# Start of a four-layer trunk kernel: small vectors in two parts, tokens ahead of the second modulation chunk, norm sums of layer 0 ahead of the third

## What was changed

The 30 vectors become 6 (`c_ctx`, `c`, norm gains, modulation bias, conv weights and bias), counted by `vec_in`, and 24, counted by the new `vec_late`; `a_out_g` goes from ScalarE's queue to SyncE's. `c_ctx` and `c` are ScalarE's first issues and lie in a block of their own. SyncE issues the tokens before the second modulation chunk. The late vectors are turned after the second fold part, and behind them come the norm's squares, sums and square roots of layer 0; its reciprocal runs on VectorE in the middle of the fold. The copy of the state vector `n0` moves behind the fold.

```diff
-VECTORS = 30
+VECTORS = 6
+VECTORS_LATE = 24
@@ plan
-            phases += mod(0, 0) + folds[0] + folds[1] + mod(0, 1) + folds[2] + mod(0, 2) + folds[3]
-            phases += mod(0, 3) + folds[4]
-        phases += [("norm", l, 0, 2)]
+            phases += mod(0, 0) + folds[0] + folds[1] + mod(0, 1) + folds[2] + late + [("norm", l, 0, 2)]
+            phases += mod(0, 2) + folds[3] + mod(0, 3) + folds[4]
+        else:
+            phases += [("norm", l, 0, 2)]
@@ sync
-            for n in range(2):
-                mod_chunk(0, n)
+            mod_chunk(0, 0)
             for n in range(NT):
                 src = i["x_prompt"][0] if n == 0 else i["x_sample"][0, (n - 1) * P:n * P]
                 sp.dma_start(XIN[n], src).then_inc(x_in, 16)
+            mod_chunk(0, 1)
             sp.wait_ge(const_dve, 1)
-            rows(sp, V_SKIP, i["a_skip"])
...
+            rows(sp, V_OG, i["a_out_g"], vec_late)
+            rows(sp, V_SKIP, i["a_skip"], vec_late)
...
@@ tensor
             pe.wait_ge(vec_in, 16 * VECTORS)
             transposes(tile("vec", 0, 0), [(lambda ps, n=n: ps[:, n * P:(n + 1) * P], vrow[:, n * P:(n + 1) * P])
-                                           for n in range(4)])
-
-            transposes(tile("vec", 0, 1), [(lambda ps: ps[:, 0:P], vrow[:, 2 * P:3 * P])])
+                                           for n in range(2)])
+
+            transposes(tile("vec", 0, 1), [(lambda ps: ps[:, 0:2 * KD], vrow[0:2 * KD, 4 * P:5 * P])])
...
+            def late_vectors():
+
+                pe.wait_ge(vec_late, 16 * VECTORS_LATE)
+                for n in range(2):
+                    transposes(tile("late", 0, n), [(lambda ps: ps[:, 0:P], vrow[:, (2 + n) * P:(3 + n) * P])])
...
                         fold(0, h)
+                        if h == 1:
+                            late_vectors()
+                            norm(0)
                         if h < AH - 1:
                             mod_part(0, h + 1)
-                norm(l)
+                else:
+                    norm(l)
@@ scalar
+            rows(act, V_CTX, i["c_ctx"])
+            rows(act, V_C, i["c"])
             rows(act, V_NORM, i["norm_g"])
             rows(act, V_BMOD, i["b_mod"])
             rows(act, V_CW, i["a_conv_w"])
             rows(act, V_CB, i["a_conv_b"])
-            rows(act, V_OG, i["a_out_g"])
-            rows(act, V_CTX, i["c_ctx"])
-            rows(act, V_C, i["c"])
...
-                    for n in range(1, 4):
+                    mod_part(0, 1)
+                    for n in range(2):
+                        move(tile("late", 0, n), vec[:, seg((2 + n) * P, P)], lambda ps: ps[:, 0:P])
+                    norm(0)
+                    for n in range(2, 4):
                         mod_part(0, n)
-                norm(l)
+                else:
+                    norm(l)
+                norm_scale(l)
@@ vector
+            def inverse(l):
                 for n in range(2):
                     moved(dve, tile("norm", l, n))
+                link(nc.vector.reciprocal(mix[:, 0:W], rstd[:, :]))
...
                 for n in range(12):
+                    if n == 6 and l == 0:
+                        inverse(0)
...
                 ins.then_inc(gfold_ready, 1)
+                if l == 0:
+                    for n in range(2):
+                        moved(dve, tile("late", 0, n))
+                n0 = vec[:, seg(V_N0 + 32 * A_BEFORE[l], 32)].rearrange("p (d n) -> p n d", d=2)
+                nc.vector.tensor_copy(n0q.rearrange("p (n x d) -> p n x d", x=16, d=2),
+                                      n0.unsqueeze(2).to_broadcast([P, AH * HT, 16, 2])).then_inc(n0_ready, 1)
```

More of the change, by code:

```diff
@@ L70, in plan @@
     phases = [("vec", 0, 0, 2), ("load", 0, 0, 6)]
+    late = [("late", 0, 0, 2)]
     def mod(l, *parts):
@@ L173, in trunk @@
         V_CW, V_CB = P, P + 96
-        V_OG, V_SKIP, V_BOG, V_CTX, V_C, V_BA, V_QG, V_KG = (2 * P + x for x in (0, 32, 64, 72, 80, 88, 96, 97))
+        V_OG, V_SKIP, V_BOG, V_BA, V_QG, V_KG = (2 * P + x for x in (0, 32, 64, 88, 96, 97))
         V_N0 = 3 * P
+        V_CTX, V_C = 4 * P, 4 * P + KD
         def v3(t, n, w=W):
@@ L221, in trunk @@
         gsel = kw[1][:, TC:TC + P]
-        vrow = cst[0][:, 0:4 * P]
+        vrow = cst[0][:, 0:5 * P]
         r_ig, r_x, r_t = (t[0:64, 0:TC] for t in (pm[0], pm[1], fl[0]))
@@ L298, in trunk @@
         vec_in, x_in = sem("vec_in"), sem("x_in")
+        vec_late = sem("vec_late")
         late_in = sem("late_in")
@@ L420, in trunk, with rows @@
         block = ctx.enter_context(nc.Block())
-        def rows(eng, r0, w):
+        def rows(eng, r0, w, landed=vec_in):
             n = 1
@@ L429, in rows @@
             eng.dma_start(vrow[r:r + n // P, b * P:(b + 1) * P], flat.rearrange("(r c) -> r c", c=P)
-                          ).then_inc(vec_in, 16)
+                          ).then_inc(landed, 16)
         @block.sync
@@ L472, in _ @@
                 sp.dma_start(XIN[n], src).then_inc(x_in, 16)
+            mod_chunk(0, 1)
             sp.wait_ge(const_dve, 1)
-            rows(sp, V_SKIP, i["a_skip"])
-            rows(sp, V_BOG, i["b_out_g"])
-            rows(sp, V_BA, i["b_b_a"])
+            rows(sp, V_OG, i["a_out_g"], vec_late)
+            rows(sp, V_SKIP, i["a_skip"], vec_late)
+            rows(sp, V_BOG, i["b_out_g"], vec_late)
+            rows(sp, V_BA, i["b_b_a"], vec_late)
             for g in range(G):
@@ L480, in _ @@
                                  i["state_mlstm_n"].rearrange("a j d h (g k p) -> g k (a j d h) p", g=G, k=HT)[g, k]
-                                 ).then_inc(vec_in, 16)
+                                 ).then_inc(vec_late, 16)
             for r0, g in ((V_QG, i["c_q_g"]), (V_KG, i["c_k_g"])):
                 for half in range(2):
-                    sp.dma_start(vrow[r0 - 2 * P:r0 - 2 * P + 1, seg(2 * P + half * CDH, CDH)], g).then_inc(vec_in, 16)
+                    sp.dma_start(vrow[r0 - 2 * P:r0 - 2 * P + 1, seg(2 * P + half * CDH, CDH)], g).then_inc(vec_late, 16)
             for l, kind in enumerate(KINDS):
@@ L1076, in _ @@
                                   allow_slow_non_contiguous=True).then_inc(late_in, 16)
-            move(tile("vec", 0, 0), vec[:, :])
+            move(tile("vec", 0, 0), vec[:, 0:2 * P], lambda ps: ps[:, 0:2 * P])
             move(tile("vec", 0, 1), sc.rearrange("p (k r) -> p r k", r=QR)[:, 0:2, :],
-                 lambda ps: ps[:, V_CTX - 2 * P:V_CTX - 2 * P + 16].rearrange("p (r k) -> p r k", r=2), ACT.Silu)
+                 lambda ps: ps[:, 0:2 * KD].rearrange("p (r k) -> p r k", r=2), ACT.Silu)
             for n in range(2 * NT):
@@ L1122, in norm, with norm_scale @@
                     move(tile("norm", l, n), rstd[:, c0:c1], lambda ps: ps[:, 0:c1 - c0], ACT.Sqrt, bias=eps[:, 0:1])
+            def norm_scale(l):
                 act.wait_ge(mod_ready, l + 1)
@@ L1412, in mod_vectors, with norm @@
                     ALU.add, ALU.mult).then_inc(mod_ready, 1)
-            def norm(l):
+            def inverse(l):
                 for n in range(2):
                     moved(dve, tile("norm", l, n))
+                link(nc.vector.reciprocal(mix[:, 0:W], rstd[:, :]))
+            def norm(l):
+                if l:
+                    inverse(l)
                 inv = mix[:, 0:W]
-                link(nc.vector.reciprocal(inv, rstd[:, :]))
                 dve.wait_ge(mod_ready, l + 1)
@@ L1469, in prepare @@
                     moved(dve, tile("fold", l, t))
-                n0 = vec[:, seg(V_N0 + 32 * A_BEFORE[l], 32)].rearrange("p (d n) -> p n d", d=2)
-                nc.vector.tensor_copy(n0q.rearrange("p (n x d) -> p n x d", x=16, d=2),
-                                      n0.unsqueeze(2).to_broadcast([P, AH * HT, 16, 2])).then_inc(n0_ready, 1)
                 w5 = wt4.rearrange("p (m o f) -> p m f o", m=3, o=4)
                 for n in range(12):
+                    if n == 6 and l == 0:
+                        inverse(0)
                     x, m = divmod(n, 3)
```

## The computation

```python
def _rmsnorm(x, g):
    xf = x.astype(F32)
    y = xf * lax.rsqrt(jnp.mean(xf * xf, axis=-1, keepdims=True) + EPS)
    return (y * g.astype(F32)).astype(x.dtype)

def _modulate(x, g, mod):
    shift, scale, gate = jnp.split(mod, 3, axis=-1)
    return _rmsnorm(x, g) * (1 + scale) + shift, gate
...
    for l in range(DEPTH):
        kind, j = l % N_MIXERS, l // N_MIXERS
        mod_p = (scc @ w_mod[l] + b_mod[l])[None, None, :]     # scc = silu(c_ctx)
        mod_s = (sc @ w_mod[l] + b_mod[l])[:, None, :]         # sc = silu(c)
        hp, gp = _modulate(yp, norm_g[l], mod_p)
        hs, gs = _modulate(ys, norm_g[l], mod_s)
        if kind == 0:
            pa = (a_w_in[j], a_conv_w[j], a_conv_b[j], a_wq[j], ..., a_out_g[j], a_skip[j], a_w_out[j])
            op, Cf, nf, mf = _mlstm_mixer(hp, zC, zn, zm, *pa)
            os_, _, _, _ = _mlstm_mixer(hs, state_mlstm_C[:, j], state_mlstm_n[:, j], state_mlstm_m[:, j], *pa)
        ...
        yp = yp + gp * op
        ys = ys + gs * os_
```

## The kernel as it stood

| | us |
|---|---|
| median of three runs | 1717.45 |
| profiled execution, its own time | 1717.04 |
| its span | 1715.3 |
| TensorE matmul busy | 1541.5 (90%) |
| VectorE busy | 590.9 (34%) |
| ScalarE busy | 453.4 (26%) |
| mean granted TensorE clock | 0.957 of full speed |

### Profiler output for the unedited kernel

How to read it: one execution, slowest core, us unless ns; L and a number is a source line. 1 busy time by engine, 2 the same in 40 slices (tenths; PEclk the granted TensorE clock), 3 DMA queues, 4 the chain that set the end, 5 groups by cost and what they waited for, 6 DMA issues and landing times.

```text
span 1715.3 us, 16218 instructions
## 1 busy us (share of the span) xinstructions
PE 1541.5 (90%) x6277; PEld 884.2 (52%) x6277; DVE 590.9 (34%) x1006; ACT 453.4 (26%) x816; POOL 157.5 (9%) x158
## 2 busy tenths in 40 slices
PE   3898998999989899967889999788799997999898
PEld 2454554444545544556555545555455554454455
DVE  0432003555520203276420055461523105556500
ACT  2301225333400113352211112452200225434100
POOL 1000001101100000053026100000100001111000
PEclk9999999999989999988999999899899998999999
DMA  6424224444532221254036323352213342332220
GB/s 198 150 98 156 89 98 115 132 164 134 144 98 99 78 98 49 98 204 165 0 123 154 111 79 110 111 197 95 64 49 101 110 102 79 87 86 76 97 96 39
DMA packets 97891, 185.97 MB, mean 108 GB/s; under 512 B 6144, under 2 KB 22880, under 8 KB 97824
## 3 DMA queue, kind: packets, MB, share of 16 engines
q1 hardware_dynamic: 88568, 158.41, 28.9%
q0 software_dynamic: 8640, 26.46, 4.8%
q10 hardware_dynamic: 616, 0.16, 0.1%
HBM read 164.47 MB, written 20.54 MB: 108 GB/s over the span
## 4 chain that ended last, share of the span: by engine, by line
PE 81%; DVE 9%; ACT 4%; issue 2%; SPq 1%; DMA 1%; DVEq 0%; ACTq 0%
PE acc L543 65%; PE mix L543 15%; PE acc L608 1%; DMA ring<-in_w_mod 1%; DVE dx L1678 1%; DVE rd L1579 1%; DVE fqk L1714 1%; PE mix L980 1%; DVE mix L1418 1%; DVE hT L1609 1%; SPq L479 1%; ACT ak L1134 1%; ACT cp L1343 0%; DVE rstd L1725 0%; DVE xc L1617 0%
## 5 line engine op out<-in xcount | busy, mean ns | idle before, releaser
L543 PE MATMUL acc<-hT,ring 128*128 128x385 f32 x1664 | 551.1, 493 | 15.8 <-DVE hT L1425 14.4
L543 PEld LDWEIGHTS acc<-hT,ring 128*128 128x128 f32 x1664 | 318.9, 192 | 245.9 <-issue 25.0
L543 PE MATMUL acc<-z,ring 128*128 128x385 f32 x512 | 170.7, 495 | 2.8 <-DVE xc L1617 1.8
L543 PEld LDWEIGHTS acc<-z,ring 128*128 128x128 f32 x512 | 98.5, 193 | 74.6 <-issue 8.4
L543 PE MATMUL mix<-ring,qs 128*128 128x512 f32 x256 | 112.5, 597 | 7.8 <-DVE qs L1581 7.8
L1437 DVE SCALAR_TENSOR_TENSOR y<-acc,modv,y 128x128 f32 x64 | 23.4, 413 | 233.5 <-PE acc L543 233.5
L543 PEld LDWEIGHTS mix<-ring,qs 128*128 128x128 f32 x256 | 48.3, 191 | 73.4 <-issue 73.4
L543 PE MATMUL acc<-ring,hT 128*128 128x512 f32 x192 | 84.9, 604 | 0.0
L1525 DVE SCALAR_TENSOR_TENSOR pm<-pm,fl 64x384 f32<-64x384 f32 x2 | 1.1, 552 | 181.9 <-ACT fl L1208 181.9
L543 PEld LDWEIGHTS acc<-ring,hT 128*128 128x128 f32 x192 | 37.1, 194 | 47.6 <-issue 47.6
L543 PE MATMUL acc<-vtok,kw 128*128 128x512 f32 x128 | 61.1, 617 | 0.0
(11 more groups left out here) (301 smaller groups left out, 1906.4 us busy)
## 6 DMA issues: line engine op xcount, KB each, us to landing
ring<-in_w_mod SPq DMA_DIRECT2D x48, 1024.0 KB, 7.3
ring<-in_a_w_in SPq DMA_DIRECT2D x32, 1024.0 KB, 7.4
ring<-in_state_mlstm_C SPq DMA_DIRECT2D x64, 256.0 KB, 7.1
out_new_C<-cst POOLq DMA_DIRECT2D x32, 512.0 KB, 3.3
ring<-in_a_w_out SPq DMA_DIRECT2D x16, 1024.0 KB, 7.9
ring<-in_c_w_in SPq DMA_DIRECT2D x16, 1024.0 KB, 7.2
ring<-in_b_w_in SPq DMA_DIRECT2D x12, 1024.0 KB, 6.5
ring<-in_b_w_out SPq DMA_DIRECT2D x4, 1024.0 KB, 6.3
```

What stands on the lines that cost most here:

```text
L543: return nc.tensor.matmul(out, lhsT=lhsT, rhs=rhs, start=start, stop=stop)
```

## Timing with the edit

Change in run time: -0.63%.

The changed kernel takes 1705.89 us (median of five runs, 1703.53 to 1711.04) against 1717.45 us before: a ratio of 0.9937 with a 95% interval of 0.9923 to 0.9951, so 8.4 to 13.2 us less.

What follows compares the result with a forecast made beforehand. The prediction took TensorE to set the pace from its first matmul up to the layer's projection and beyond. 11.9 us from the earlier start and about 1 us from the norm made 13: 1717.4 - 13 = 1704 us, range 1698 to 1711.

Steps and rivals of the forecast that it cites:

- Sizing the start by bytes: Kernel start: tokens bind; 2.1 MB chunk, 0.7 MB small transfers, 1.57 MB tokens; 4.4 MB moved at about 16.3 us; 11.9 us gained.
- the forecast of 22.2 us: First modulation row: starts near 22.2 instead of 34.1 us, 5.9 us after the first token transpose.
- The strongest way to the other side: Start: shared engines land vectors or tokens at 22.5 us; 4 us left, 2 to 3 lost; about 1716 us; no separate chance.
- The norm's move: Layer 0: 5.5 us of norm sums and the 2.57 us reciprocal go ahead of the third modulation chunk; net about 1 us.
- 4.8 us of wait that goes: TensorE's wait behind the norm sums at their old place, 71.92 - 67.13 us, mostly goes.
- 3.5 us that stay: Between last fold and projection: folds, bias and scaling on VectorE still stand there, about 3.5 us.
- 1 us of new waits: Norm's new place: TensorE waits about 1 us for squares and square roots.
- the sums would cost TensorE the same at the new place: Ahead of the third modulation chunk: the 5.5 us of norm sums cost TensorE the same as before.

## Review

### Why the prediction was right

The prediction was 1704 us, 1698 to 1711, 13 us less than before; the kernel took 1705.9 us, 8.4 to 13.2 us less.

**Main cause: TensorE starts about 12 us earlier, because its first transposes wait for six small vectors and the tokens instead of thirty vectors behind both big chunks.** The wait of 26.3 us became 14.2 us for the vectors and 1.8 us for the tokens, and the first modulation row moved from 34.11 to 22.36 us. With this start alone, and the norm in its old place, the kernel took 1706.95 us against 1717.15; with the tokens still first but all vectors waited for again it took 1717.24 us. What held the last vector back was not bytes alone: in the kernel before, SyncE issued its last twenty rows one by one from 11.6 to 23.0 us, about 0.6 us each, and the wait ended when the last of them had landed. Whether issuing these rows faster would have done as well as the split was not tried.

**Sizing the start by bytes: right.** The step was to count what is left ahead of the tokens (one chunk of 2.1 MB, 0.7 MB of small transfers, 1.57 MB of tokens) and to read from the old trace when that much had moved: 16.3 us. The tokens were transposed from 16.89 us on, the vectors from 14.22 us (12 to 14 had been estimated), and the row began 0.2 us behind the forecast of 22.2 us. That this is closer than the tokens' 0.6 us is luck: from the first token transpose to the row took 5.5 us, where 5.9 had been forecast.

**Both halves are needed.** With the tokens back behind the second chunk the row began at 27.89 us and the time was 1711.16 us, so about half of the gain. With the tokens first but thirty vectors waited for, the gain was gone. The strongest way to the other side was that the queues share the engines, so that vectors or tokens still land with the second chunk at 22.5 us; in the change it did not happen. Its price was too high for tokens that land late: it left 4 us of the start and a time of about 1716 us, but with the tokens at 22.4 us the row still came 6.2 us earlier than before.

**The norm's move, put at 1 us of gain: not clear of noise, and one of its terms was wrong.** The sum itself does not come out: 4.8 us of wait that goes, less 3.5 us that stay, less 1 us of new waits, are 0.3 us and not 1. What it left out is the 1.2 us in which TensorE stood idle ahead of the sums at their old place, which go too. The waits were sized well: the one between the last fold and the projection was forecast at 3.5 us and is 3.75, the new ones for squares and square roots at 1 us and are 0.87 + 0.43 us. All in all TensorE's idle time around the norm fell from 1.19 + 4.79 to 0.87 + 0.43 + 3.75 us, by 0.9 us.

The step that failed is that the sums would cost TensorE the same at the new place: they take 7.16 us instead of 5.49, at a granted clock of 0.76 instead of 1.00. In the four traces that have the sums at the new place they take 6.93 to 7.16 us, in the two that have them at the old place 5.49. On the spot the 1.7 us are more than the 0.9 us that the waits gave. TensorE had been waiting for VectorE and ScalarE just before: 1.36 us of work in the 3 us ahead of the sums. That the low clock there follows from those waits was not tried, and that the whole span pays for it is not shown, since the lower level held for 150.5 us in all both before and after. In time the move gave 1717.85 us against 1717.15 with the old start (a ratio of 1.0004, 0.9993 to 1.0015), and 1705.89 against 1706.95 us with the early one: 0.7 us lost and 1.1 us gained, neither clear of noise.

**The clock's early loss was made up later in this pair of executions.** At the projection only 6.9 us of the gain were left, because an early stretch at half clock was longer in this execution (0.53 over 11 us) than before (0.50 over 3.4 us), and because of the sums. But between 150 and 500 us the kernel before lost 5.1 us more than the changed one, so that the difference grew back to 12 us and stayed. The length of the early stretch follows neither part of the change: it was also long with the old start and the norm moved (0.52 over 10.6 us), and short, some 3.4 us, with the norm moved and either the tokens put back or all vectors waited for. One execution of each kernel was traced, so whether the length changes between executions of one kernel is not shown. A gain read at 65 us from this pair of traces alone would have been 5 us too small.

### What to carry to other kernels

Before the first matmul, look at what its wait counts: a semaphore that counts every small transfer starts the kernel when the last and least urgent one lands. Split it by first use, and put what is used first ahead of the next big chunk on the same queue. Here the bytes that remained ahead, at the rate of the old trace, gave the tokens' arrival to 0.6 us. When work is moved to another place to save a wait, price the work itself there too: here the sums took 1.7 us longer where 0.9 us of waits were saved.

### What the runs showed of the hardware

The granted clock's low stretches moved between kernels that do nearly the same work there: the first one lasted some 3.4 us before, 7 us with the start alone and 10 us after, while the whole spans had nearly the same mean clock (0.957, 0.954 and 0.956). The five runs of the changed kernel differ in their mean clock too: 1703.53 us at 0.957, 1707.89 and 1711.04 us at 0.954. Each thousandth of the mean clock is 1.7 us of a span of 1703 us, so a difference of 1 us, such as the norm's move, cannot be told from such runs.

The early stretch began near a short wait of 1.2 us, in which TensorE waits for ScalarE's copy of the fold weights. In the kernel before and in the changed one (a wait that ends at 29.3 us) the clock fell within it. That the wait makes it fall is not shown: with the old start and the norm moved the clock fell about 0.4 us ahead of the wait, in a microsecond (38.5 to 39.5 us, granted clock 0.91) in which TensorE was busy all the time. The Trainium skill, page "TensorE: Matmul & The Clock Gate", section "What's actually happening", states that the clock is at half speed by default and that activity releases it; the changed kernel's trace does not bear this out in its early stretch, where the clock stayed low while TensorE was busy for 9.83 of 11 us.
